# First products behind a norm taken from x times its weight, with the token scale applied to the results

## The edit

For norms 0, 4 and 6 the first products behind the norm are taken from x times the norm's weight, without the token scale rs: ScalarE makes the high part and the square of each x tile, VectorE the low part, as soon as the tile is there (in `post`, between the additions of the norm before). The matmuls that sum the squares stand among the matmuls of the first two products. Each result is multiplied by rs when VectorE takes it out of PSUM. For w_xq and w_up that holds for all such products of the stage up to h_hi's next use; behind norm 0 only the four fq products do so, and h with its scale is made afterwards, behind two of the fq evacuations, for ff and all later products of w_in. The third product goes to two single PSUM banks, so three results can stand before rs is known. In the MLP VectorE does max(0) and the scale in one operation, and ScalarE squares twice (once for the value, once for its high part). Memory products alternate with output products, their transposes move into the third branch, and GpSimd no longer waits for x before it splits the first slots of w_up.

```diff
--- before.py
+++ after.py
-    w_in(C_FF, 1, "ff"), w_in(C_FQ, 4, "fq"), w_in(C_FK, 4, "fk"), w_in(C_FV, 4, "fv")
+    w_in(C_FQ, 4, "fq"), w_in(C_FF, 1, "ff"), w_in(C_FK, 4, "fk"), w_in(C_FV, 4, "fv")
...
-    s.extend(("w_out", 0, KT, P * n, P, [("out", n)]) for n in range(KT))
-    s.extend(("w_mem_k", 0, KT, P * n, P, [("memk", n)]) for n in range(4))
-    s.extend(("w_mem_v", 0, KT, P * n, P, [("memv", n)]) for n in range(4))
+    for n in range(KT):
+        s.append(("w_out", 0, KT, P * n, P, [("out", n)]))
+        kind = ("memk", "memv")[n // 4]
+        s.append(("w_mem_" + kind[3], 0, KT, P * (n % 4), P, [(kind, n % 4)]))
...
-        def norm_added(pool, k):
-
-            pool.wait_ge(x_ready, since(x_ready, KT * (1 + (3, 5, 7).index(k))))
-
         def pool_layer(pool, l):
             for s in range(N_SLOTS):
-                if s == SLOT_OF["up", 0, 0]:
-                    norm_added(pool, 5)
                 split_slot(pool, l, s)
                 if s == SLOT_OF["gate", 2, SPLIT - 1]:
                     pool_hgrn(pool)
...
+        def norm_products(pe, k, names, hi, lo, base):
...
-            for k in range(KT):
-                pe.wait_ge(h_lo_ready, since(h_lo_ready, wait_h + k + 1))
+            for t in range(KT):
...
                         c = slice(a * HALF, (a + 1) * HALF)
                         dst = G[:, a, 0:HALF]
-                        pe.matmul(dst, whi[:, k, :], h_hi[:, k, c], start=k == 0, stop=False)
-                        pe.matmul(dst, whi[:, k, :], h_lo[:, k, c], start=False, stop=False)
-                        last = pe.matmul(dst, wlo[:, k, :], h_hi[:, k, c], start=False, stop=k == KT - 1)
-                    if k == KT - 1:
+                        pe.matmul(dst, whi[:, t, :], hi[:, t, c], start=t == 0, stop=False)
+                        pe.matmul(dst, whi[:, t, :], lo[:, t, c], start=False, stop=False)
+                        last = pe.matmul(dst, wlo[:, t, :], hi[:, t, c], start=False, stop=t == KT - 1)
+                    if t == KT - 1:
                         last.then_inc(fill_sem(name), 1)
+                if t < KT // 2:
+                    square_tile(pe, k, t)
+            for t in range(KT // 2, KT):
+                square_tile(pe, k, t)
...
-            gemm_pair(pe, (("ff", 0), ("fq", 0)), 0)
-            for n in range(1, 4):
-                gemm(pe, ("fq", n), h_hi, h_lo)
+            norm_products(pe, 0, (("fq", 0), ("fq", 1)), r_hi, r_lo, XG0)
+            third_product(pe, ("fq", 2), r_hi, r_lo)
+            gemm(pe, ("fq", 3), r_hi, r_lo)
+            gemm(pe, ("ff", 0), h_hi, h_lo, wait_h=H0)
             pe.wait_ge(ff_vector, since(ff_vector, 2))
             for tb in range(TB + 1):
...
-                if n % (KT // 2) == 0:
-                    memory_transposes(4 * n // KT), memory_transposes(4 * n // KT + 1)
-                gemm(pe, ("out", n), h_hi, h_lo, wait_h=KT if n == 0 else None)
-            emptied(pe, ("memT", 3)), emptied(pe, ("memT", 2))
-            memory("memk", 0)
+                gemm(pe, ("out", n), h_hi, h_lo, wait_h=MERGED if n == 0 else None)
...
+                    emptied(pe, ("memT", 3)), emptied(pe, ("memT", 2))
...
                     transposes(pe, (kind, "tok", b), [(tile[:, n, P * b:P * b + P], P * n) for n in range(4)])
...
+            norm_products(pe, 4, (("xq", 0), ("xq", 1)), h_hi, h_lo, XG4)
+            third_product(pe, ("xq", 2), h_hi, h_lo)
+            gemm(pe, ("xq", 3), h_hi, h_lo)
...
-                    gemm_pair(pe, (("up", 0, 0), ("up", 0, 1)), 3 * KT)
-                for n in range(0 if g else 2, KT):
+                    norm_products(pe, 6, (("up", 0, 0), ("up", 0, 1)), h_hi, h_lo, XG6)
+                    third_product(pe, ("up", 0, 2), h_hi, h_lo)
...
+            def x_parts(act, k, base, gcol, hi):
+
+                for t in range(KT):
+                    if base is not None:
+                        act.wait_ge(x_ready, since(x_ready, base + t + 1))
+                    nc.scalar.activation(hi[:, t, :], x[:, t, :], ACT.Copy, scale=gT(gcol + t, gcol + t + 1)) \
+                        .then_inc(h_hi_ready, 1)
+                    nc.scalar.activation(SQUARES[k][:, t, :], x[:, t, :], ACT.Square).then_inc(square_ready, 1)
...
-                        if m >= 1:
-                            act.wait_ge(r32_ready, since(r32_ready, 1 + g * KT + m))
-                            copy(r_hi[:, m - 1, :], S["t2"][:, (m - 1) % 2, :]).then_inc(r_hi_ready, 1)
-                    act.wait_ge(r32_ready, since(r32_ready, 1 + g * KT + KT))
-                    copy(r_hi[:, KT - 1, :], S["t2"][:, (KT - 1) % 2, :]).then_inc(r_hi_ready, 1)
+                        i = g * KT + m
+                        emptied(act, last_piece(("up", g, m)))
+                        if i >= 2:
+                            act.wait_ge(r_lo_ready, since(r_lo_ready, 4 + i - 1))
...
+            def x_low(v, t, base, gcol, hi, lo, l):
+                v.wait_ge(h_hi_ready, since(h_hi_ready, base + t + 1))
+                V.scalar_tensor_tensor(lo[:, t, :], x[:, t, :], gT(gcol + t, gcol + t + 1, l), hi[:, t, :].bitcast(F32),
+                                       ALU.mult, ALU.subtract).then_inc(h_lo_ready, 1)
+
+            def post(v, k, gcol, tmp, *then):
 
                 v.wait_ge(rs_ready, since(rs_ready, k + 1))
-                for t in range(KT + 1):
+                for t in range(KT + 2):
                     if t < KT:
                         n[0] += 1
-                        V.scalar_tensor_tensor(tmp[:, t, :], U[:, t, :], gT[:, gcol + t:gcol + t + 1], rs,
+                        V.scalar_tensor_tensor(tmp[:, t, :], U[:, t, :], gT(gcol + t, gcol + t + 1), rs,
                                                ALU.mult, ALU.mult).then_inc(vector_chain, 1)
-                    if t:
+                    if 1 <= t <= KT:
                         v.wait_ge(vector_chain, n[0] - 1 if t < KT else n[0])
                         V.tensor_tensor(x[:, t - 1, :], x[:, t - 1, :], tmp[:, t - 1, :], ALU.add).then_inc(x_ready, 1)
+                    if t >= 2 and then:
+                        x_low(v, t - 2, *then)
...
                     if b == 2 and m == KT - 2:
                         for t in range(KT - 4):
-                            low(v, t, KT, U)
-
...
+            def queries(v, m):
+                for part, _, _ in pieces(("fq", m)):
+                    filled(v, part)
+                for part, src, c in pieces(("fq", m)):
+                    for j in range(2):
+                        r = slice(64 * j, 64 * j + 64)
+                        ins = V.scalar_tensor_tensor(like(S["fq"][r, 2 * m + j, c], src), src[r], FOX_DIM ** -0.5,
+                                                     like(rs[r, c], src), ALU.mult, ALU.mult)
+                        if j:
+                            ins.then_inc(empty_sem(part), 1)
+
+            def h_parts(v):
+                for t in range(KT + 1):
+                    if t < KT:
+                        V.scalar_tensor_tensor(U[:, t, :], x[:, t, :], gT(V_NORM + t, V_NORM + t + 1), rs,
+                                               ALU.mult, ALU.mult).then_inc(h32_ready, 1)
+                    if t:
+                        low(v, t - 1, H0, U)
+
...
                 square_sum(v, 3, sq)
-                post(v, 3, V_NORM + KT, sq)
-                square_sum(v, 4, sq)
-                h_pre(v, 4, 2 * KT, V_NORM + 2 * KT)
                 for kind, tile in (("memk", S["mk_tok"]), ("memv", S["mv_tok"])):
                     for b in range(MB):
                         name = (kind, "tok", b)
                         filled(v, name)
                         V.tensor_copy(tile[:, b, :], bank_of(name)).then_inc(empty_sem(name), 1)
+                post(v, 3, V_NORM + KT, sq, XG4, V_NORM + 2 * KT, h_hi, h_lo, layer_now[0])
+                v.wait_ge(rs_ready, since(rs_ready, 5))
+                for m in range(4):
+                    for part, src, c in pieces(("xq", m)):
+                        filled(v, part)
+                        V.tensor_tensor(like(S["xq"][:, m, c], src), src, like(rs[:, c], src), ALU.mult) \
...
-                V.engine_nop().then_inc(r32_ready, 1)
+                v.wait_ge(rs_ready, since(rs_ready, 7))
                 for g in range(MLP_GROUPS):
-                    for m in range(KT):
-                        emptied(v, ("up", g, m))
-                        t2 = S["t2"][:, m % 2, :]
-                        if m >= 2:
-                            v.wait_ge(r_lo_ready, since(r_lo_ready, 4 + g * KT + m - 1))
-                        V.tensor_tensor(t2, S["t1"][:, m % 2, :], S["t1"][:, m % 2, :], ALU.mult).then_inc(r32_ready, 1)
-                        v.wait_ge(r_hi_ready, since(r_hi_ready, 4 + g * KT + m + 1))
-                        V.tensor_tensor(r_lo[:, m, :], t2, r_hi[:, m, :].bitcast(F32), ALU.subtract) \
-                            .then_inc(r_lo_ready, 1)
+                    for m in range(KT + 1):
```

(171 more changed lines are left out.)

116 lines of the change are left out of this document (44 added, 72 removed).

## The program it belongs to

```python
def rmsnorm(x, g):
    xf = x.astype(jnp.float32)
    y = xf * lax.rsqrt(jnp.mean(xf * xf, axis=-1, keepdims=True) + EPS)
    return (y * g.astype(jnp.float32)).astype(x.dtype)

def trunk_layer(x, pos, past, mem_k, mem_v, ...):
    h = rmsnorm(x, g_norm[0])
    (fq, fk, fv, ff, cq, ckv, kpe, hq, hf, hi, hg, ga, gb, gc) = jnp.split(h @ w_in, idx, axis=-1)
    ...                     # three branches: o_fox, o_mla, o_hg
    merged = (jax.nn.sigmoid(ga) * (o_fox @ w_branch[0]) + jax.nn.sigmoid(gb) * (o_mla @ w_branch[1])
              + jax.nn.sigmoid(gc) * (o_hg @ w_branch[2]))
    x = x + rmsnorm(merged @ w_out, g_norm[1])
    h = rmsnorm(x, g_norm[2])
    qx = (h @ w_xq).reshape(B, T, X_HEADS, X_DIM)
    ox = attend(qx, mem_k, mem_v, None, None, X_DIM ** -0.5).reshape(B, T, X_HEADS * X_DIM)
    x = x + rmsnorm(ox @ w_xo, g_norm[3])
    h = rmsnorm(x, g_norm[4])
    u = jnp.square(jax.nn.relu(h @ w_up)) @ w_down
    x = x + rmsnorm(u, g_norm[5])

# per layer, for the prompt: mem_k = mem_prompt @ w_mem_k[l], mem_v = mem_prompt @ w_mem_v[l]  (256 memory tokens)
```

## Where the time went without the edit

| what | value |
|---|---|
| median of 3 runs | 2964.42 us (2962.39 to 2989.03) |
| profiled execution, its span | 2961.37 us, 2959.5 us |
| TensorE (PE) busy | 2619.6 us, 89% of the span, mean granted clock 0.931 |
| VectorE (DVE), GpSimd (POOL), ScalarE (ACT) busy | 1455.8, 1484.9, 644.4 us |
| TensorE's share of the chain that ended last | 74%, VectorE's 15% |
| end of the last output product's evacuation to the first score of the cross-attention, layer 0 | 892.4 to 979.2 us |
| spacing of two output products (first evacuations at 879.19 and 885.23 us) | 6.04 us |
| first transposes of the gate's logarithms copied out by VectorE, layer 0 | 68.44 us |

### One profiled run, no edit

The page is one execution under the profiler, slowest core; times in us unless marked ns, Lnnn a source line. Parts: engine busy times, 40 slices in busy tenths (PEclk is TensorE's granted clock), DMA queues, the critical chain, the costliest instruction groups (busy, mean ns, idle before and its releaser), DMA issues.

```text
span 2959.5 us, 43128 instructions
## 1 busy us (share of the span) xinstructions
PE 2619.6 (89%) x18614; PEld 2436.0 (82%) x18614; DVE 1455.8 (49%) x1634; ACT 644.4 (22%) x1475; POOL 1484.9 (50%) x700
## 2 busy tenths in 40 slices
PE   7889989977996879999888899999779868899997
PEld 7869958976895879999878697599669867899997
DVE  3334334688558363443452253256876474623444
ACT  2141131125122330110122301311251224200111
POOL 4405503763466347777553064047536661577774
PEclk8988999998998989999989899999899988899998
DMA  4403301320222113333223033023203221223331
GB/s 128 123 29 88 93 10 43 86 75 1 88 76 78 44 50 86 86 86 87 72 58 109 29 102 79 10 58 86 61 8 100 75 83 29 61 84 85 85 91 54
DMA packets 353958, 205.68 MB, mean 69 GB/s; under 512 B 22253, under 2 KB 347177, under 8 KB 353641
## 3 DMA queue, kind: packets, MB, share of 16 engines
q1 hardware_dynamic: 320056, 170.94, 20.7%
q10 hardware_dynamic: 33712, 31.97, 3.4%
HBM read 191.63 MB, written 11.26 MB: 69 GB/s over the span
## 4 chain that ended last, share of the span: by engine, by line
PE 74%; DVE 15%; ACT 5%; issue 2%; DMA 2%; POOL 1%; ACTq 0%; SPq 0%; DVEq 0%; POOLq 0%
PE psum L633 18%; PE psum L631 18%; PE psum L632 18%; PE psum L678 3%; PE psum L713 2%; DVE h_lo L1591 1%; PE psum L972 1%; PE psum L866 1%; PE psum L662 1%; DVE sq L1600 1%; DVE x L1604 1%; DVE hg L1817 1%; DVE square_sum_and_rs L1579 1%; DVE sq L1957 1%; PE psum L792 1%
## 5 line engine op out<-in xcount | busy, mean ns | idle before, releaser
L558 POOL TENSOR_TENSOR w_hi<-w_raw,zero 128x1024 fp32r<-128x1024 f32 x318 | 615.0, 1934 | 1337.3 <-PE psum L633 1190.7
L631 PE MATMUL psum<-h_hi,w_hi 128*128 128x272 f32 x3168 | 930.6, 294 | 65.5 <-DVE h_lo L1591 17.7
L633 PE MATMUL psum<-h_hi,w_lo 128*128 128x272 f32 x3168 | 929.1, 293 | 0.0
L632 PE MATMUL psum<-h_lo,w_hi 128*128 128x272 f32 x3168 | 924.1, 292 | 0.0
L561 POOL TENSOR_TENSOR w_lo<-w_raw,w_hi 128x1024 fp32r<-128x1024 f32 x318 | 807.4, 2539 | 25.0
L631 PEld LDWEIGHTS psum<-h_hi,w_hi 128*128 128x128 f32 x3168 | 610.4, 193 | 71.1 <-issue 24.0
L632 PEld LDWEIGHTS psum<-h_lo,w_hi 128*128 128x128 f32 x3168 | 611.0, 193 | 0.1
L633 PEld LDWEIGHTS psum<-h_hi,w_lo 128*128 128x128 f32 x3168 | 608.7, 192 | 0.0
L631 PE MATMUL psum<-r_hi,w_hi 128*128 128x272 f32 x1536 | 445.5, 290 | 16.0 <-DVE r_lo L1972 13.2
L633 PE MATMUL psum<-r_hi,w_lo 128*128 128x272 f32 x1536 | 447.3, 291 | 0.0
L632 PE MATMUL psum<-r_lo,w_hi 128*128 128x272 f32 x1536 | 443.7, 289 | 0.0
(11 more groups left out here) (358 smaller groups left out, 3329.9 us busy)
## 6 DMA issues: line engine op xcount, KB each, us to landing
w_raw<-in_w_in SPq DMA_DIRECT2D x116, 512.0 KB, 3.8
w_raw<-in_w_up SPq DMA_DIRECT2D x64, 512.0 KB, 4.0
w_raw<-in_w_down SPq DMA_DIRECT2D x64, 512.0 KB, 4.0
w_raw<-in_w_branch SPq DMA_DIRECT2D x24, 512.0 KB, 3.4
w_raw<-in_w_out SPq DMA_DIRECT2D x16, 512.0 KB, 3.9
fKc<-in_cache_fox_k ACTq DMA_DIRECT2D x4, 1024.0 KB, 8.9
w_raw<-in_w_mem_k SPq DMA_DIRECT2D x8, 512.0 KB, 3.8
w_raw<-in_w_mem_v SPq DMA_DIRECT2D x8, 512.0 KB, 3.7
```

What stands on the lines that cost most here:

```text
L558: nc.gpsimd.tensor_tensor(w_hi[:, at % SPLIT, :], raw[:, at % RAW, :], zero[:, 0:1].to_broadcast([P, KT * P]), ALU.add).then_inc(high_spli ...
L631: pe.matmul(dst, whi[:, k, :], hi[:, k, c0:c1], start=k == 0, stop=False)
L632: pe.matmul(dst, whi[:, k, :], lo[:, k, c0:c1], start=False, stop=False)
L633: last = pe.matmul(dst, wlo[:, k, :], hi[:, k, c0:c1], start=False, stop=k == kt - 1)
```

## A guess before measuring

TensorE was taken to bound the kernel. Gains of 24 us (norm 6), 10 us (MLP), 10 us (norms 3 and 4) and 0 (norm 0) made 44 us together: 2920 us, range 2885 to 2952 us.

## On the chip

Run time went down by 0.66%.

The changed kernel takes 2956.54 us (median of 11 runs, 2943.23 to 2965.61), the kernel before 2975.42 us over its 11 runs (2962.39 to 2989.03). The ratio is 0.9934, 95% interval 0.9905 to 0.9962: faster by 0.66%, some 20 us. The profiled execution has a span of 2944.8 us against 2959.5 us.

The account below looks back on a forecast made before the run.

Parts of the forecast that it names:

- norm 6, before w_up: At norm 6 the third w_up product starts 9 to 14 us earlier, say 12, twice: 24 us.
- MLP: At the turn from w_up to w_down, the square on VectorE leaves the waiting chain: about 10 us come back.
- norms 3 and 4 with the memory products: Alternation hides memory products' splits, loses about 1.8 us in each of eight periods; stage ends some 5 us earlier, twice: 10 us.
- norm 0, before w_in: Early start is lost again: ff comes last, TensorE idles about 10 us before the gate logarithms; 0 in sum.
- way to the other side: TensorE idles in alternating periods and before logarithms, then runs at lower clock: 44 us eaten, 25 more, 2990 us; slower 0.07.
- premise that the matmuls stay the same in number: Whole kernel: TensorE's matmul count is unchanged, so the change can only take away its idle stretches at the norms.

## Afterwards

### Why the prediction was wrong

2920 us (2885 to 2952) was forecast, a gain of 44 us; the kernel takes 2956.54 us, ratio 0.9934 to the kernel before (0.9905 to 0.9962), a gain of some 20 us. The forecast's terms for both layers were 24 us (norm 6, before w_up), 10 us (MLP), 10 us (norms 3 and 4 with the memory products) and 0 us (norm 0, before w_in). In the profiled executions these stretches are 30.3 and 8.6 us shorter and 3.0 and 15.2 us longer. So the last two terms failed, and the excess at norm 6 hid part of it.

**The main cause of the outcome.** The gain is the early start of the w_up products at norm 6: with the old form of norm 6 alone put back the ratio is 1.0016 (0.9986 to 1.0046). What keeps it small is first of all norm 0: with the old form of norm 0 alone put back the ratio is 0.9892 (0.9864 to 0.9921), and the first part of each layer is 9.7 and 7.2 us shorter. The second loss is the alternation of memory and output products: without it the stage of norms 3 and 4 is 4.6 and 4.7 us shorter per layer, so it takes away what norm 4 gains.

**Norm 6, forecast 12 us per layer: right in its mechanism.** In the changed kernel the third product starts 26.6 us behind the start of the residual update instead of 39.8 us, and the stretch around it is 15.1 us shorter per layer. Putting norm 6 back returns 10.7 us of that. One part was overlooked: the kernel before let GpSimd wait for x, so that the first two w_up splits fell on the making of h. The kernel before without that wait is 3.2 us shorter per layer in this stretch.

**The MLP, forecast 10 us: right.** TensorE's wait at the turn from w_up to w_down fell from 13.2 to 1.5 us, and the MLP behind its first w_down product is 4.3 us shorter per layer.

**Norm 0, forecast 0 in sum: the first term that failed.** The forecast set the early start of the products against some 10 us in which TensorE idles before the gate logarithms, and let the two cancel. The idling came about as said; what else the new order costs was put at nothing. The early start is 6.0 us in layer 0 (third product at 42.24 against 48.22 us) and, against the last w_down product taken out, 11.6 us in layer 1. From there to the gate logarithms it is 33.5 us instead of 19.8: 9.2 us in which TensorE stands still, as ff, from which the logarithms are made, is now the last of five products and its chain waits in VectorE's queue behind the lower bound and two fq evacuations; 3.7 us in which ff waits for h tile by tile; 0.8 us that no wait accounts for. Behind the start of the logarithms the first fk result comes another 2.7 us later: from 66 to 82 us the granted clock is 0.59 of full (1.00 in the same window of the kernel before), from 70 to 80 us it is 0.50, the lower of the two levels (1.2 instead of 2.4 GHz), and the transposes there take 5.6 us instead of 3.4. The forecast had the lower clock only in its way to the other side. Sum: +10.5 us in layer 0, +4.7 us in layer 1. With the chain of ff moved forward in the queue the wait fell to 5.5 us and the stretch by 2.7 and 3.0 us, so order explains a part; the rest is the chain itself, which earlier ran under three fq products.

**Norms 3 and 4 with the memory products, forecast 5 us earlier per layer: 1.0 and 2.0 us later, the second term that failed.** The wait for an output product's split was seen, and its size was near (1.8 forecast, 2.15 us measured, seven times per layer). The period was not: about 10.9 us were forecast (the forecast's own parts, 6.0, 2.9 and 1.8, give 10.7), and 12.0 us were measured on average, because every second pair takes 10.6 instead of 9.1 us, in windows with a mean granted clock of 0.86. Over seven periods 1.1 us are 7.7 us per layer, about what was missed. From the second half of the first output product to the first score it is 136.2 us, as before to a tenth. With the memory products put behind the output products again, and all else as in the change, this part of the layer is 4.6 and 4.7 us shorter than with alternation, and 3.6 and 2.7 us shorter than in the kernel before: so much the new form of norm 4 brings without alternation. The forecast's premise that the matmuls stay the same in number missed here too: the squares of norm 4 are now summed by 32 matmuls per layer instead of 4, and four groups of 0.92 us of them, 3.7 us, lie on the chain that ended last. No run takes this price by itself.

**What stays open.** A stretch of attention and branches whose code did not change was 3.9 and 2.3 us longer. In the fourteen such stretches of the seven profiled executions the length lies between 653 and 669 us, the granted clock between 0.927 and 0.900, and length times clock between 601.5 and 606.2 us. So most of this scatter is the granted clock; three kernels with the same code up to there show 656.2 to 666.1 us. What makes the clock differ was not found, and the 3.9 and 2.3 us are not counted as an effect of the change.

### What to carry to other kernels

Taking a factor out of a product and applying it to the result pays where all products that follow can do the same, as behind norm 6; where a later product still needs the scaled tensor, ask which short chain hung on the product that is now last, and what covered it. Before interleaving two kinds of products, set the preparation of each one's weights against the one product that runs meanwhile: a long product covers a short one's split, but not the other way round. And a stretch of idle TensorE can cost more than its length: here the products behind 9.2 us of idling ran at half the granted clock at first.

### What the runs showed of the hardware

At norm 0 VectorE's operations on 128x544 with two operands in SBUF stretch from 0.7 us to between 2.3 and 2.9 us while GpSimd splits weights; one on 128x4 elements took 1.83 us instead of 0.22 in the kernel before. Those with one operand in PSUM do not: the first fq evacuations took 0.72 us each, from 43.38 us on, while a split ran from 42.1 to 46.5 us. The Trainium skill, SBUF — State Buffer, section "Who interferes with whom", says that a VectorE instruction with two SBUF inputs contends with a GpSimd instruction that reads SBUF, and that one with at most one SBUF input does not unless it runs in a two-port mode; these rows agree. Having one operand is not enough, though: the addition of 1 to a gate, 128x544 from SBUF to SBUF, took 0.43 us alone and 1.65 us from 798.40 us on, with a split running from 797.85 us; that it ran in such a mode no run shows. In the MLP the changed evacuation reads PSUM and takes 0.71 us on average; at norm 0 h is made from SBUF alone under running splits.

With waits of 2.15 us, one per period of 12.0 us on average, the granted clock did not hold: its mean was 1.00 in one 12 us window and 0.86 in the next, in regular alternation. With the output products back to back in the kernel that has the memory products behind them, TensorE was busy without a break from 880 to 904 us and the clock was 1.00.
